# Two DRAM round trips replaced by TensorE matmuls: gate sums for the attention, and the modulation row

### What does this kernel compute?

```python
def forgetting_attention_group(q, k, v, f_raw, f_bias):
    ...
    logf = jax.nn.log_sigmoid(f_raw.astype(f32) + f_bias.astype(f32))
    c = jnp.cumsum(logf, axis=1).transpose(0, 2, 1)
    scale = FOX_DH ** -0.5
    ...
        sc = (jnp.einsum("bqhd,bkhd->bhqk", q[:, s:e], k[:, :e]) * scale
              + c[:, :, s:e, None] - c[:, :, None, :e])
        ...
        p = jax.nn.softmax(jnp.where(causal, sc, MASK_VALUE), axis=-1)
        outs.append(jnp.einsum("bhqk,bkhd->bqhd", p, v[:, :e]))
    ...

def second_block(x, c, positions, ada_w, ada_b, ...):
    ...
    c_act = jax.nn.silu(c)
    for l in range(DEPTH):
        mod = c_act @ ada_w[l] + ada_b[l]
        shift1, scale1, gate1, shift2, scale2, gate2 = jnp.split(mod, N_MOD, axis=-1)
        h = modulate(rmsnorm_2(x, norm1_g[l]), shift1, scale1)
        ...
```

### What was edited?

The gate sums stay on chip. For each head, ahead of the scores of its first tile (m = 0), TensorE multiplies `csum` by a matrix that picks row h for all 128 output partitions (512 columns and 16 more, into PSUM banks 0 and 1), and ScalarE copies the result to `cb`, applying the factor 8 that VectorE applied before. TensorE waits for that copy before it goes on, since the scores use the same banks; and at m = 0 it also waits for the copy out of bank 1 of an earlier step (`x_tc`). VectorE waits for the copy where it waited for the DMA.

The 12 modulation sums, their ScalarE copies and the two DMAs go. After the second down tile, TensorE runs 48 matmuls instead, each with 128 columns of `macc` as the stationary matrix and one column of ones as the moving one, so that `mod` comes out as 48 columns of one PSUM bank. VectorE adds the bias from there after the fourth down tile instead of the eighth.

```diff
@@ -305,8 +305,6 @@
         by_slot = lambda a: a.rearrange("p (t h k) -> p t h k", t=SC, h=PH)
         slot_gate, slot_cell = gate_of[:, DEN:SEC], cell_of[:, DEN:SEC]
 
-        mod_dram = nc.dram_tensor("mod_row", (MODS * P,), F32, kind="Internal").ap()
-        sums = nc.dram_tensor("gate_sums", (FH, T), F32, kind="Internal").ap()
         spill = nc.dram_tensor("gelu_spill", (PK, P, SEC), F32, kind="Internal").ap()
 
         S = {n: sem(n) for n in (
@@ -318,9 +316,9 @@
             "g_rhs", "g_pre", "g_diff", "g_tok", "g_exp", "g_amat", "g_nm", "g_prep",
             "g_p", "g_pc", "g_y", "g_lvD", "g_lvE", "g_ks", "g_r", "g_v", "g_vc", "g_fin", "g_state", "g_o",
             "g_osq", "g_orec", "g_otok", "g_oT", "g_on",
-            "sums_out", "sums_in0", "sums_in1", "x_s", "x_sc", "zx_in", "half_done", "half_res", "g_d1", "g_d2", "x_exp", "x_nrm", "x_t", "x_tc", "x_o", "x_oc", "x_csum",
+            "x_cb", "x_cbc", "x_s", "x_sc", "zx_in", "half_done", "half_res", "g_d1", "g_d2", "x_exp", "x_nrm", "x_t", "x_tc", "x_o", "x_oc", "x_csum",
             "out_done", "res_done", "sq1_ready", "col_sq", "ffn_ps", "ffn_sil", "ffn_hid", "final_done",
-            "cact_ready", "ada_in0", "ada_in1", "mod_acc", "mod_row", "mod_taken", "mod_in", "mod_ready", "shifted", "x2_ready",
+            "cact_ready", "ada_in0", "ada_in1", "mod_acc", "mod_done", "mod_ready", "shifted", "x2_ready",
             "p2_ready", "p2_taken", "tab", "qk_sq", "qk_ms", "qk_std", "qk_n", "qk_rot", "qk_done",
             "mix_cv", "a_s", "a_sc", "a_exp", "a_p", "a_t", "a_tc", "a_o", "a_oc",
             "m_sq", "m_ms", "m_std", "m_done", "out2_done", "res2_done", "h2_split", 
@@ -475,17 +473,8 @@
             for n in range(2, 6):
                 c0 = 1024 if n == 2 else wf + (n - 3) * 512
                 fill(n, halves(n, w[:, :, c0:c0 + 512]), "proj_ready", (4, 8, 12, 17)[n - 2])
-            sp.wait_ge(S["x_csum"], 1)
             sp.wait_ge(S["proj_ready"], 29)
             sp.dma_start(xT2, io["xT"].rearrange("(c p) t -> p c t", p=P)).then_inc(S["zx_in"], 16)
-            sp.dma_start(sums, csum).then_inc(S["sums_out"], 16)
-            sp.wait_ge(S["sums_out"], 16)
-            sp.wait_ge(S["g_prep"], 4 * NT - 1)
-            sp.wait_ge(S["g_amat"], GH * NT)
-            for h in range(FH):
-                if h >= 2:
-                    sp.wait_ge(S["x_sc"], (h - 1) * NT)
-                sp.dma_start(cb[:, h % 2, :], sums[h:h + 1, :].to_broadcast([P, T])).then_inc(S[f"sums_in{h % 2}"], 16)
             wo = io["w_out"].rearrange("(c p) n -> p c n", p=P)
             for k in range(2):
                 fill(F_OUT + k, halves(F_OUT + k, wo[:, :, k * 512:(k + 1) * 512]), "g_lvE", len(ITEMS))
@@ -529,11 +518,6 @@
 
 
 
-            sp.wait_ge(S["mod_taken"], MODS * P // MOD_W)
-            sp.dma_start(mod_dram.rearrange("(o n) -> o n", o=1), macc[0:1, :]).then_inc(S["mod_in"], 16)
-            sp.wait_ge(S["mod_in"], 16)
-            with nc.allow_non_contiguous_dma(reason="small vectors"):
-                sp.dma_start(mod[:, :], mod_dram.rearrange("(c p) -> p c", p=P)).then_inc(S["mod_in"], 16)
             w2 = io["w_in2"].rearrange("(c p) n -> p c n", p=P)
             fill(F_Q2, halves(F_Q2, w2[:, :, 0:512]), "out_done", 2 * DC - 1)
             fill(F_KV2, halves(F_KV2, w2[:, :, 512:768], 256), "out_done", 2 * DC)
@@ -960,8 +944,13 @@
                 lo, hi = (h % 2) * FD, (h % 2) * FD + FD
                 if s:
                     pe.wait_ge(S["x_sc"], s)
-                if m == NT - 1 and s >= 3:
+                if m in (0, NT - 1) and s >= 3:
                     pe.wait_ge(S["x_tc"], s - 2)
+                if m == 0:
+                    pick = const("pick", FH)[:, h * P:(h + 1) * P]
+                    mm(psum[:, 0, :], pick, csum[:, 0:512], start=True, stop=True)
+                    mm(psum[:, 1, 0:T - 512], pick, csum[:, 512:T], start=True, stop=True).then_inc(S["x_cb"], 1)
+                    pe.wait_ge(S["x_cbc"], h + 1)
                 q = fqk[lo:hi, h // 2, m * P:m * P + rows]
                 first = min(512, keys)
                 last = mm(psum[0:rows, 0, 0:first], q, fqk[lo:hi, 4 + h // 2, 0:first], start=True, stop=True)
@@ -1064,21 +1053,11 @@
                                   uT[:, c, 0:SEC], start=c == 0, stop=c == DC - 1)
                 last.then_inc(S["ffn_ps"], 1)
 
-            def mod_sum(k):
-
-                pe.wait_ge(S["mod_acc"], k + 1)
-                if k >= 2:
-                    pe.wait_ge(S["mod_taken"], k - 1)
-                mm(psum[0:1, 6 + k % 2, :], const("ones")[:, 0:1], macc[:, k * MOD_W:(k + 1) * MOD_W],
-                   start=True, stop=True).then_inc(S["mod_row"], 1)
-
             for n in range(FC // 2):
                 w = slot[(F_GU + n) % 2].rearrange("p (g c n) -> p g c n", g=2, c=DC)
                 pe.wait_ge(*fill_done(F_GU + n))
                 for k in range(2):
                     gate_up_tile(w, k, 2 * n + k - 1 if n else None, first=n == 0 and k == 0)
-                if n >= 2:
-                    mod_sum(n - 2)
 
             for f in range(DC):
                 n = F_DOWN + f
@@ -1091,12 +1070,11 @@
                         pe.wait_ge(S["ffn_hid"], c + 1)
                     last = mm(psum[:, 4 + f % 2, :], w[:, c, :], hid[:, c, :], start=c == 0, stop=c == FC - 1)
                 last.then_inc(S["out_done"], 1)
-                if f == 0:
-                    mod_sum(9)
-                    mod_sum(10)
-                elif f == 1:
-                    mod_sum(11)
-                    pe.wait_ge(S["mod_taken"], MODS * P // MOD_W)
+                if f == 1:
+                    pe.wait_ge(S["mod_acc"], MODS * P // MOD_W)
+                    for j in range(MODS):
+                        last = mm(psum[:, 7, j:j + 1], macc[:, j * P:(j + 1) * P], const("ones")[:, 0:1], start=True, stop=True)
+                    last.then_inc(S["mod_done"], 1)
                 if f >= 2:
                     mean_part(2, f - 2, u2)
                     mean_part(0, f - 2, sq1, "sq1_ready", 0)
@@ -1432,6 +1410,17 @@
                 act.wait_ge(S["g_osq"], 2 * m + 1)
                 f_(orms[0:R, m % 2, :], osum[0:R, m % 2, :], ACT.Sqrt, bias=eps[0:R, 0:1], scale=1.0 / GD).then_inc(S["g_osq"], 1)
 
+            def attend_sums(h):
+
+                act.wait_ge(S["x_cb"], h + 1)
+                if h == 0:
+                    act.wait_ge(S["g_prep"], 4 * NT - 1)
+                    act.wait_ge(S["g_amat"], GH * NT)
+                if h >= 2:
+                    act.wait_ge(S["x_sc"], (h - 1) * NT)
+                f_(cb[:, h % 2, 0:512], psum[:, 0, :], ACT.Copy, scale=FD ** 0.5)
+                f_(cb[:, h % 2, 512:T], psum[:, 1, 0:T - 512], ACT.Copy, scale=FD ** 0.5).then_inc(S["x_cbc"], 1)
+
             def attend_exp(s):
                 h, m, rows, keys = fox(s)
                 a = sc[0:rows, s % RING_S, 0:keys]
@@ -1465,6 +1454,8 @@
                 if s is not None:
                     if 0 <= s - 3 < STEPS:
                         attend_turned(s - 3)
+                    if s < STEPS and s % NT == 0:
+                        attend_sums(s // NT)
                     if 0 <= s - 1 < STEPS:
                         attend_exp(s - 1)
                     if s == STEPS:
@@ -1476,19 +1467,11 @@
             std(1, [psum[:, 6, :]], SEC)
 
 
-            def take_mod(k):
-                act.wait_ge(S["mod_row"], k + 1)
-                f_(macc[0:1, k * MOD_W:(k + 1) * MOD_W], psum[0:1, 6 + k % 2, :], ACT.Copy).then_inc(S["mod_taken"], 1)
-
             for k in range(FC):
                 act.wait_ge(S["ffn_ps"], k + 1)
                 if k >= 2:
                     act.wait_ge(S["ffn_hid"], k - 1)
                 f_(sil[:, k % 2, :], psum[:, k % 2, :], ACT.Silu).then_inc(S["ffn_sil"], 1)
-                if k >= 6 and k % 2 == 0:
-                    take_mod(k // 2 - 3)
-            for k in range(8, 12):
-                take_mod(k)
 
             def squares2(ready):
                 for c in range(DC):
@@ -1722,8 +1705,7 @@
 
             settle(dve.tensor_scalar(gln[0:FH, :], gabs[0:FH, :], 0.0, 1.0, ALU.mult, ALU.add))
             dve.wait_ge(S["gate_y"], 3)
-            settle(dve.tensor_tensor_scan(csum, gln[0:FH, :], gabs[0:FH, :], 0.0, ALU.mult, ALU.subtract))
-            dve.tensor_scalar(csum, csum, FD ** 0.5, None, ALU.mult).then_inc(S["x_csum"], 1)
+            dve.tensor_tensor_scan(csum, gln[0:FH, :], gabs[0:FH, :], 0.0, ALU.mult, ALU.subtract).then_inc(S["x_csum"], 1)
 
             flat = lambda a: a.rearrange("p h t -> p (h t)")
             per_head = lambda a: a.unsqueeze(2).to_broadcast([a.shape[0], GH, P])
@@ -1807,7 +1789,7 @@
 
             def attend_sums(h):
 
-                dve.wait_ge(S[f"sums_in{h % 2}"], 16 * (h // 2 + 1))
+                dve.wait_ge(S["x_cbc"], h + 1)
                 full = (NT - 1) * P
                 tiles = lambda a: a.rearrange("p (j k) -> p j k", k=P)
```

(6 more changed lines are left out.)

### What does the profiler show before the change?

How to read it: one execution, slowest core, us unless ns; L and a number is a source line. 1 busy time by engine, 2 the same in 40 slices (tenths; PEclk the granted TensorE clock), 3 DMA queues, 4 the chain that set the end, 5 groups by cost and what they waited for, 6 DMA issues and landing times.

```text
span 2702.6 us, 31994 instructions
## 1 busy us (share of the span) xinstructions
PE 2581.7 (96%) x11025; PEld 1382.8 (51%) x11025; DVE 1272.8 (47%) x2585; ACT 666.4 (25%) x1153; POOL 1100.0 (41%) x701
## 2 busy tenths in 40 slices
PE   6999899989999999879899999999999969999998
PEld 5776577734444444434345444444444435555555
DVE  2322354432223200564258798522222269888887
ACT  2212122310000001212121433322223323333332
POOL 0001111000000000000008888888888878888884
PEclk9999799999999999989999999999999979999999
DMA  6210100133453323274213666666666779999996
GB/s 158 75 48 0 44 13 9 63 124 125 134 177 125 95 64 90 67 259 176 78 63 49 132 152 152 152 152 153 152 153 153 166 267 390 369 365 366 367 364 238
DMA packets 420142, 424.27 MB, mean 157 GB/s; under 512 B 105945, under 2 KB 336345, under 8 KB 419937
## 3 DMA queue, kind: packets, MB, share of 16 engines
q1 hardware_dynamic: 342242, 355.88, 40.0%
q0 software_dynamic: 77824, 67.41, 11.6%
HBM read 362.15 MB, written 61.06 MB: 157 GB/s over the span
## 4 chain that ended last, share of the span: by engine, by line
PE 66%; POOL 24%; issue 5%; DVE 3%; ACT 1%; DMA 1%; SPq 0%; DVEq 0%; POOLq 0%; ACTq 0%
POOL dense_gates L691 24%; PE psum L1063 11%; PE psum L1119 8%; PE psum L797 7%; PE psum L1288 6%; PE psum L1289 6%; PE psum L1287 6%; PE psum L1092 6%; PE psum L967 1%; PE psum L801 1%; PE psum L983 1%; PE psum L1047 1%; PE psum L993 1%; PE psum L895 1%; PE psum L955 1%
## 5 line engine op out<-in xcount | busy, mean ns | idle before, releaser
L691 POOL DMA_INDIRECT dense_gates<-arena x384 | 639.5, 1665 | 435.8 <-DVE arena L2142 319.1
L1265 PE MATMUL psum<-arena 128*128 128x512 bf16 x1024 | 388.1, 379 | 0.0
L1266 PE MATMUL psum<-arena 128*128 128x512 bf16 x1024 | 388.1, 379 | 0.0
L1264 PE MATMUL psum<-arena 128*128 128x512 bf16 x1024 | 388.1, 379 | 0.0
L1287 PE MATMUL psum<-arena 128*128 128x384 bf16 x1024 | 333.0, 325 | 25.4 <-DVE arena L2181 25.4
L1288 PE MATMUL psum<-arena 128*128 128x384 bf16 x1024 | 337.0, 329 | 0.0
L1289 PE MATMUL psum<-arena 128*128 128x384 bf16 x1024 | 336.4, 328 | 0.0
L2147 DVE TENSOR_TENSOR arena<-arena 128x1024 bf16<-128x1024 f32 x128 | 158.4, 1238 | 364.7 <-ACT arena L1588 364.1
L1119 PE MATMUL psum<-arena 128*128 128x512 f32 x656 | 300.6, 614 | 20.2 <-ACT arena L1505 10.0
L1063 PE MATMUL psum<-arena 128*128 128x512 f32 x704 | 306.4, 596 | 5.0 <-DVE arena L1678 5.0
L684 POOL MEMSET arena<- 128x384 f32 x1 | 0.4, 417 | 624.3 <-DVE arena L1932 624.3
(11 more groups left out here) (315 smaller groups left out, 3041.5 us busy)
## 6 DMA issues: line engine op xcount, KB each, us to landing
arena<-in_uT SPq DMA_DIRECT2D x128, 512.0 KB, 4.5
arena<-in_v SPq DMA_DIRECT2D x128, 512.0 KB, 4.7
gelu_spill<-cst SPq DMA_DIRECT2D x128, 256.0 KB, 2.3
arena<-in_ada_w SPq DMA_DIRECT2D x12, 2048.0 KB, 13.0
dense_gates<-arena SPq DMA_DIRECT2D x4, 6144.0 KB, 39.8
arena<-gelu_spill SPq DMA_DIRECT2D x128, 192.0 KB, 4.7
arena<-dense_gates SPq DMA_DIRECT2D x128, 192.0 KB, 5.4
arena<-in_w_in SPq DMA_DIRECT2D x22, 1024.0 KB, 7.4
```

The source lines that it names most:

```text
L691: pool.indirect_dma_start(gate_cells, bass.IndirectOffsetOnAxis(ap=cell_of[:, n:n + 1], axis=0), gate_of[:, n:n + 1], None, compute_op=ALU ...
L1264: mm(psum[:, bank, :], hi[:, c, :], h2hi[:, c, :], start=c == 0, stop=False)
L1265: mm(psum[:, bank, :], hi[:, c, :], h2lo[:, c, :], start=False, stop=False)
L1266: last = mm(psum[:, bank, :], lo[:, c, :], h2hi[:, c, :], start=False, stop=c == DC - 1)
```

### How long did it take before?

| | before |
|---|---|
| time, median of 3 | 2695.8 us (2695.65 to 2704.44) |
| profiled execution | 2704.44 us, span 2702.6 us |
| mean granted TensorE clock | 0.973 of full |
| TensorE matmul busy | 2581.7 us (96%) |
| VectorE / ScalarE / GpSimd busy | 47% / 25% / 41% |
| chain that ended last | PE 66%, POOL 24%, issue 5%, DVE 3%, ACT 1%, DMA 1% |

### What happened to the run time?

New time over old: 1.0172, so slower.

The changed kernel takes 2742.26 us (median, 2742.01 to 2747.49) against 2695.73 us before: a ratio of 1.0172, with a 95% interval from 1.0157 to 1.0186, so about 46 us slower. The time lies above the range of the prediction (2697 to 2732). The kernel before takes one of two times, near 2696 us (mean granted clock 0.977) or near 2704 us (0.973), and its profiled execution is one of the longer (2704.44); the two profiles, with spans of 2702.6 and 2739.9 us, therefore differ by only 37 us.

What follows compares the result with a forecast made beforehand. The prediction took TensorE to bound both places. It summed 2695.8 + 18 (seven heads' stalls) - 0.5 (first head) + 0.5 (modulation) = 2714, and predicted 2713 us, range 2697 to 2732.

Steps and rivals of the forecast that it cites:

- the direction: Whole kernel: slower, 2713 us predicted; chance of slower 0.63, within 0.5% 0.31, faster by over 0.5% 0.06.
- DMAs off the path: Attention and modulation: DMAs off the chain give nothing back when removed; only the first, in the attention, does.
- the stall per head: Attention, a head's first tile: wait for bank 1, pick, ScalarE's copy; about 2.9 us, taken as 2.6 for seven heads, +18.
- The first head: Attention, first head: the 3.19 us DMA on the chain goes, a pick and copy at half clock come; about -0.5 us.
- the clock was named as an extra: Attention stalls: each new stall is a chance of another half-clock stretch worth some 5 us, which can add to the sum.
- the 2714: Whole kernel: the forecast sum in us, 2695.8 + 18 - 0.5 + 0.5.
- the price of the 48 modulation matmuls: Modulation: 48 new matmuls set by loading 128 columns of weights, 0.24 us each, so 11.5 us.
- The twelve old sums: Modulation: two old sums took 1.81 us, so removing twelve gives back 11 us; net with the new matmuls about +0.5.
- The way in which it might have ended not slower: First 40 us of attention: clock rises earlier without the 3.19 us wait, existing waits half absorb the stalls; about 2697 us.

### Why was the prediction wrong?

**The main cause.** The changed kernel is 46 us slower (2742.26 against 2695.73) because TensorE, which sets the end in both places, got some 24 us of new serial work in the attention and, on top of that, ran work that the change does not touch at half clock. With the gate sums alone kept on chip and the modulation left as it was, the kernel took 2740.98 and 2742.97 us in two measurements (ratios 1.0157 and 1.0168): this part makes 42 to 46 us of the loss. With the modulation alone changed it was 0.5 to 7 us slower (ratio 1.0014, 1.0002 to 1.0026).

**Right: the direction, and that DMAs off the path are worth nothing when removed.** Of the eight per-head reads of the gate sums VectorE waited only for the first, which stood on the chain with 3.19 us; no engine waited for the two DMAs of the modulation row.

**Right in mechanism, too small: the stall per head.** The forecast was 2.6 us for each of seven heads, 18 us: a wait for the copy out of bank 1, the pick, a wait for ScalarE's copy, with nothing to fill them. The trace shows 3.1 us at six heads (348.34 to 351.48 us at one of them: 1.16 of waiting, about 1.2 of pick, 0.76 of waiting again) and 4.2 at the one that starts at half clock, 23 us in all; none of it was won back. The first head was forecast to gain 0.5 us, as its 3.19 us DMA goes. From the first matmul after the projections to its second score matmul it took 5.5 us (296.00 to 301.49) against 4.3 (296.86 to 301.19), so it lost 1.2.

**Wrong: the clock was named as an extra and left out of the sum.** The forecast said that each new stall is a chance of a stretch at half clock worth some 5 us, and then put nothing of it into the 2714. It is the term that was missing. The time at half clock from 280 to 680 us, the attention and what follows it, rose from 65 to 89 us; if work takes twice as long there, 24 us more cost about 12, by estimate. Two runs show that the time at half clock follows from TensorE's idle time. With 22 matmuls that nobody reads put into the waits, the scores of a head started no earlier, yet the kernel with only the gate sums changed went from 2740.98 to 2730.11 us, and the time at half clock from 82 to 68 us. With the wait for bank 1 taken away, 8.1 us of waits in all, it went from 2742.97 to 2718.78 us: 24 us, three times the waits, and the time at half clock from 89 to 68 us.

The Trainium skill says, in "TensorE: Matmul & The Clock Gate", Part 1, that the half rate is the default state and that activity is what lifts the throttle. The trace agrees in the attention: matmuls of 128 by 128 that start every 0.22 us start every 0.43 us behind a stall, until the clock rises again 7 us later.

**Wrong: the price of the 48 modulation matmuls.** They were put at 0.24 us each, 11.5 in all, from five matmuls with short moving data that stood between others. That price is right at full clock: spread between long matmuls they cost 0.22 us each, with the granted clock at 1.00. In one unbroken run they took 17.8 us, 0.37 each, because the clock fell to 0.50 during the run although TensorE's records show no idle time, and the next down tile took 21.7 us instead of 19.2. The twelve old sums gave back 13.9 us, more than the 11 forecast: the nine between the gate and up tiles gave 10.1, or 1.1 each instead of 0.9, and the last ones also waited 0.7 us for ScalarE's copy. So this part lost 6.4 us in the trace where 0.5 was forecast. With the same matmuls spread out, the trace shows a gain of 3.5 us in these stages (373.5 against 377.0), and the kernel took 2692.49 us (ratio 0.9971, 0.9959 to 0.9983).

**The way in which it might have ended not slower** was an earlier rise of the clock at the first head and stalls half absorbed by waits that were there. The clock did rise earlier there (0.68 instead of 0.61 from 297 to 350 us), but the old waits of the later heads stayed as long as they were (5.5 and 4.0 us), so nothing was absorbed.

**What stays open.** By the two traces the stretch from the last projection matmuls to the feed-forward stage grew by 33.8 us (310.7 to 344.5), by the times the gate-sum part loses 42 to 46. Most of the gap is the execution that was traced: 2704.44 us, against a median of 2695.73. The kernel with the modulation matmuls spread out runs the old attention unchanged, and its traced execution took 2692.05 us. There the same stretch takes 306.5 us (285.57 to 592.04), with 55 us at half clock where the trace of before has 65. Against it the stretch grew by 38 us, with 34 us more at half clock. Why one execution spends more time at half clock than another, with the same instructions, stays open. The split between stalls and clock is an estimate: 24 us of stalls and 12 of clock are 2 us more than the 33.8 measured. A gate-sum part without any wait of TensorE was not tried. Of the run of 48 only the place was changed, so what in such a run takes the clock down is not shown.

### What carries over to other kernels?

Here a small matmul chain put in front of an in-order TensorE cost its waits, its work, and then the slowdown of whatever ran behind it: price a new stall of 2 us with what follows at half clock, not as a chance beside the sum. Where a DMA already comes back ahead of its use, taking it away gains nothing, and work that replaces it on the engine that sets the end has to be paid in full. Many short matmuls are better dealt out between long ones than run in a block: here that turned a loss of 6.4 us into a gain of 3.5 in the stages concerned, and the kernel took 2692.49 us instead of 2703.54.

### What was not expected of the hardware?

- The granted clock fell to 0.50 in a run of 48 matmuls with one moving column each, while TensorE was busy for 5.00 of 5 us by its records. The same 48 between matmuls of 512 columns left it at 1.00.
- Adding 22 matmuls of 256 columns to idle time made the kernel 11 us faster (2740.98 to 2730.11 us).
- Taking 8.1 us of waits away gained 24 us (2742.97 to 2718.78 us).
